# Ten row slots and five weight slots, with nine work areas in place of thirteen

## The edit

The row slots become ten and the ring's slots five, each of 8 KB per partition; the work areas become nine. The gated and normalised results of the first layer's mixer are written over one of their operands, their transposes and the scratch of the norms share areas that are no longer read, and the second layer's tiles are laid out anew. The transposed queries have an area of their own in each layer. The offset in the list of buffers keeps the first ring loads on the buffers that are free.

```diff
@@ -35,10 +35,10 @@
 QP = PICKS // QUARTERS
 GROUP = 4
 GROUPS = PICKS // GROUP
-ROWS = 9
+ROWS = 10
 ALL = 2 * GROUPS
 RING = 6
-W_SLOTS, W_SIZE = 4, 2048
+W_SLOTS, W_SIZE = 5, 2048
 LOWEST = -3.0e38
 MASKED = -1.0e30
 
@@ -168,7 +168,7 @@
         w_ring = sb("w_ring", [P, W_SLOTS, W_SIZE])
 
         rows = sb("rows", [P, ROWS, 2 * D])
-        work = sb("work", [P, 13, 1024])
+        work = sb("work", [P, 9, 1024])
         gain_ffn = sb("gain_ffn", [P, D])
 
         gm_row = sb("gm_row", [P, GM_G * GM_D])
@@ -223,22 +223,27 @@
 
         hT = area(0)
 
+
         gm_u, gm_v, qk, ret_v, gate, qkT = (area(i) for i in range(1, 7))
         sT, decayed = area(7)[:, 0:512], area(7)[:, 512:1024]
-        y = area(8, 2)
-        yT = area(10, 2)
-        ret_o, junk0 = qk, area(11)
-        state = area(12)
-
-        cn, cT, qr, qrT, qnT = (area(i) for i in range(1, 6))
-        att = area(6, 2).rearrange("p (h k) -> p h k", h=MH)
-        pT = area(3, 2)
-        att_o, oT = area(1), area(2)
-        knT = area(9, 2).rearrange("p (h k) -> p h k", h=MH)
-        vals = area(11, 2).rearrange("p (b n) -> p b n", b=BLOCKS)
-        junk = area(8)
-
-        qryT = area(7)[:, 0:512]
+        state = area(8)
+        ret_o = qk
+        y = [gm_u, ret_o]
+        yT = [gm_v, qkT]
+
+        junk0, junk9 = gate, qkT
+
+
+        cn, cT, qr = area(1), area(2), area(3)
+        qnT, qrT = area(0), area(1)
+        att = area(2, 2).rearrange("p (h k) -> p h k", h=MH)
+        pT = area(0, 2)
+        att_o, oT = area(2), area(3)
+        junk = area(4)
+        knT = area(5, 2).rearrange("p (h k) -> p h k", h=MH)
+        vals = area(7, 2).rearrange("p (b n) -> p b n", b=BLOCKS)
+
+        qryT = [area(7)[:, 0:512], area(4)[:, 0:512]]
         sc_rest = found = route_work[:, 0, :]
         cand = ones = route_work[:, 1, :]
         outs = [area(1), area(2)]
@@ -345,7 +350,7 @@
         n_first = 2 * len(IN_ORDER) + 8
         n_early = n_first + 8
         buffer_of = [i % (ROWS + W_SLOTS) if i < n_first else i - n_first + 2 if i < n_early
-                     else ROWS + (i - n_early + 1) % W_SLOTS for i in range(len(chunks))]
+                     else ROWS + (i - n_early + 3) % W_SLOTS for i in range(len(chunks))]
         last_in = [max(i for i in range(n_early) if buffer_of[i] == b) for b in range(ROWS)]
 
         def wait_chunk_used(eng, i):
@@ -461,7 +466,8 @@
                 for k in range(k0, k1):
                     if k % 4 == 0:
                         w = next_chunk()
-                    mm = nc.tensor.matmul(bank, actT[:, k * P:(k + 1) * P], w[:, k % 4, :],
+                    act = actT[k // KD] if isinstance(actT, list) else actT
+                    mm = nc.tensor.matmul(bank, act[:, k % KD * P:(k % KD + 1) * P], w[:, k % 4, :],
                                           start=k == first, stop=k == last, skip_group_check=True)
                 return mm
 
@@ -537,7 +543,7 @@
                 yield 12
                 pe.wait_ge(v_normed, u + 1)
                 for i in (2, 3):
-                    transposes(u, f"yT{i}", y[:, i * 512:(i + 1) * 512], 4)
+                    transposes(u, f"yT{i}", y[i // 2][:, i % 2 * 512:(i % 2 + 1) * 512], 4)
                 out0 = fill(u, "out0")
                 wait_evac(pe, u, "yT2", "yT3")
                 project_part(out0, yT, KD, 2 * KD, KD, KD - 1).then_inc(out_halves, 1)
@@ -688,7 +694,7 @@
                     wait_evac(pe, u, f"qT{i}")
                     bank = fill(u, f"sc{i}")
                     for j in range(2 * (h1 - h0)):
-                        last = nc.tensor.matmul(bank[:, j * P:(j + 1) * P], qryT[:, at_col + j * P:at_col + (j + 1) * P],
+                        last = nc.tensor.matmul(bank[:, j * P:(j + 1) * P], qryT[lay][:, at_col + j * P:at_col + (j + 1) * P],
                                                 keysT[:, lay * 2 + j % 2, :], start=True, stop=True)
                     last.then_inc(full_of(u, f"sc{i}"), 1)
 
@@ -844,10 +850,10 @@
                 yield 12
                 if u:
                     for i in (2, 3):
-                        scale_blocks(u, f"yT{i}", half(yT, i), G_RET + 4 * (i - 2), 4)
+                        scale_blocks(u, f"yT{i}", half(yT[1], i - 2), G_RET + 4 * (i - 2), 4)
                 yield 15
                 for i in (0, 1):
-                    evacuate(u, f"yT{i}", half(yT, i))
+                    evacuate(u, f"yT{i}", half(yT[0], i))
 
             def mixer1(u):
                 b = block_of(u)
@@ -909,7 +915,7 @@
                     h0 = steps_of(u)[i][0]
                     _, width = part(i)
                     at_col = h0 % QH * 2 * P
-                    evacuate(u, f"qT{i}", qryT[:, at_col:at_col + width], width=width)
+                    evacuate(u, f"qT{i}", qryT[lay][:, at_col:at_col + width], width=width)
 
                 def scores(i):
                     dst, width = part(i)
@@ -1121,12 +1127,12 @@
                 yield 9
                 wait_evac(dve, u, "ret_o0", "ret_o1", "in2", "in3")
                 mean_squares([ret_o[:, r * RV:(r + 1) * RV] for r in range(RH)]
-                             + [gm_v[:, g * GM_D:(g + 1) * GM_D] for g in range(GM_G)], junk0)
+                             + [gm_v[:, g * GM_D:(g + 1) * GM_D] for g in range(GM_G)], junk9)
                 yield 11
                 step_done(inverse_roots(rstd[:, 0:RH + GM_G]))
                 wait_evac(dve, u, "in8", "in9")
                 for r in range(RH):
-                    nc.vector.scalar_tensor_tensor(out=y[:, 1024 + r * RV:1024 + (r + 1) * RV], in0=ret_o[:, r * RV:(r + 1) * RV],
+                    nc.vector.scalar_tensor_tensor(out=y[1][:, r * RV:(r + 1) * RV], in0=ret_o[:, r * RV:(r + 1) * RV],
                                                    scalar=rstd[:, r:r + 1], in1=gate[:, r * RV:(r + 1) * RV],
                                                    op0=ALU.mult, op1=ALU.mult)
                 for g in range(GM_G):
@@ -1136,14 +1142,14 @@
                 last.then_inc(v_normed, 1)
                 if u == 0:
                     for i in (2, 3):
-                        scale_blocks(u, f"yT{i}", yT[:, i * 512:(i + 1) * 512], G_RET + 4 * (i - 2))
+                        scale_blocks(u, f"yT{i}", yT[1][:, (i - 2) * 512:(i - 1) * 512], G_RET + 4 * (i - 2))
                 yield 14
                 wait_evac(dve, u, "in0", "in1")
                 for i in range(2):
                     bank = wait_full(dve, u, f"mix{i}")
                     for j in range(2):
                         g = 2 * i + j
-                        last = nc.vector.scalar_tensor_tensor(out=y[:, g * GM_D:(g + 1) * GM_D], in0=bank[:, j * GM_D:(j + 1) * GM_D],
+                        last = nc.vector.scalar_tensor_tensor(out=y[0][:, g * GM_D:(g + 1) * GM_D], in0=bank[:, j * GM_D:(j + 1) * GM_D],
                                                               scalar=bsT[:, g:g + 1], in1=gm_u[:, g * GM_D:(g + 1) * GM_D],
                                                               op0=ALU.add, op1=ALU.mult)
                     last.then_inc(evac_of(u, f"mix{i}"), 1)
```

## What the kernel has to compute

```python
def peer(h, w_q, sub_keys, u_tab, v_tab):
    qry = (xt @ w_q).reshape(t, PEER_HEADS, 2, PEER_HALF)
    scores = jnp.einsum('thpd,pkd->thpk', qry, sub_keys)
    top_s, top_i = lax.top_k(scores, PEER_TOPK)
    ...
    experts = i1 * PEER_N_KEYS + i2
    gates = jax.nn.softmax(best_s, axis=-1)
    def block(inp):
        xb, eb, gb = inp
        act = gelu(jnp.einsum('td,thkd->thk', xb, u_tab[eb]))
        return jnp.einsum('thk,thkd->td', gb * act, v_tab[eb])

def reference(...):
    for layer in range(DEPTH):
        h = rmsnorm(x, norm_mix[layer])
        if layer % 2 == 0:
            x = x + gmlp_retention_mixer(h, ...)
        else:
            x = x + mla(h, ...)
        h = rmsnorm(x, norm_ffn[layer])
        x = x + peer(h, ...)
    return rmsnorm(x, final_norm)
```

## Baseline

| | |
|---|---|
| median of 3 runs | 1643.64 us (1643.04 to 1647.13) |
| profiled execution | 1642.72 us, span 1641.0 us |
| PE busy | 1300.3 us, 79% |
| DVE busy | 1089.7 us, 66% |
| POOL busy | 635.1 us, 39% |
| ACT busy | 334.9 us, 20% |
| HBM read | 656.77 MB, mean 401 GB/s over the span |
| gathers of rows | 512 issues, median 10.1 us from issue to landing |
| mean granted TensorE clock | 0.905 |

### One profiled run, no edit

How to read it: one execution, slowest core, us unless ns; L and a number is a source line. 1 busy time by engine, 2 the same in 40 slices (tenths; PEclk the granted TensorE clock), 3 DMA queues, 4 the chain that set the end, 5 groups by cost and what they waited for, 6 DMA issues and landing times. The chain is left out here.

```text
span 1641.0 us, 11102 instructions
## 1 busy us (share of the span) xinstructions
PE 1300.3 (79%) x3212; PEld 598.2 (36%) x3212; DVE 1089.7 (66%) x2496; ACT 334.9 (20%) x843; POOL 635.1 (39%) x529
## 2 busy tenths in 40 slices
PE   8998989577887695978798786888899676767765
PEld 3444434233343242533344242444344232223222
DVE  1117956795657695768647696777658696868665
ACT  0203221211212122131221122232222121122111
POOL 1002322243434544424343444434344454544552
PEclk9999999798898897988999897999999888989888
DMA  9975999999999999999999999999999999999995
GB/s 372 422 290 214 418 421 422 409 377 421 402 421 415 411 408 420 410 422 411 421 422 420 420 411 420 421 404 408 412 422 419 417 417 418 413 417 417 422 416 232
DMA packets 92060, 658.56 MB, mean 401 GB/s; under 512 B 10496, under 2 KB 10512, under 8 KB 13664
## 3 DMA queue, kind: packets, MB, share of 16 engines
q0 software_dynamic: 74432, 538.82, 79.8%
q1 hardware_dynamic: 17568, 119.04, 17.7%
HBM read 656.77 MB, written 1.05 MB: 401 GB/s over the span
## 5 line engine op out<-in xcount | busy, mean ns | idle before, releaser
L768 PE MATMUL moe<-rows,diag 128*128 128x512 f32 x1628 | 845.4, 676 | 314.8 <-ACT diag L999 314.5
L422 POOL DMA_INDIRECT rows<-in_peer_uv,experts x512 | 627.7, 1226 | 965.5 <-PE moe L768 557.1
L1360 DVE CUSTOM_DVE_ANT_0 rows<-rows,h 128x1024 f32<-128x1024 f32 x512 | 616.1, 1224 | 381.9 <-DMA rows<-in_peer_uv,experts 379.5
L768 PEld LDWEIGHTS moe<-rows,diag 128*128 128x128 f32 x1628 | 343.2, 217 | 792.1 <-issue 408.5
L464 PE MATMUL ring<-w_ring,work 128*128 128x512 f32 x552 | 242.9, 593 | 4.4 <-ACT work L798 2.0
L992 ACT ACTIVATE gelus<-dots 128x4 f32<-128x4 f32 x128 | 26.3, 206 | 994.5 <-DVE dots L1360 994.5
L999 ACT ACTIVATE diag<-ident,pick_w 128x128 f32<-128x128 f32 x407 | 132.9, 391 | 127.8 <-DVE pick_w L1371 127.8
L464 PEld LDWEIGHTS ring<-w_ring,work 128*128 128x128 f32 x552 | 103.8, 190 | 130.0 <-issue 127.9
L1341 DVE SCALAR_TENSOR_TENSOR x<-rows,pick_w,x 128x1024 f32<-128x1024 f32 x105 | 134.6, 1282 | 0.5
L464 PE MATMUL ring<-rows,work 128*128 128x512 f32 x200 | 90.1, 606 | 1.8 <-DVE work L1037 1.1
L464 PEld LDWEIGHTS ring<-rows,work 128*128 128x128 f32 x200 | 38.4, 195 | 48.0 <-issue 46.4
(11 more groups left out here) (129 smaller groups left out, 632.4 us busy)
## 6 DMA issues: line engine op xcount, KB each, us to landing
w_ring<-in_peer_w_q SPq DMA_DIRECT2D x25, 1024.0 KB, 9.1
w_ring<-in_hy_w_in SPq DMA_DIRECT2D x24, 1024.0 KB, 10.1
rows<-in_hy_w_in SPq DMA_DIRECT2D x16, 1024.0 KB, 26.1
w_ring<-in_hy_w_out SPq DMA_DIRECT2D x12, 1024.0 KB, 13.5
rows<-in_peer_uv,experts POOLq DMA_INDIRECT x512, 10.1
w_ring<-in_mla_w_out SPq DMA_DIRECT2D x8, 1024.0 KB, 14.3
rows<-in_peer_w_q SPq DMA_DIRECT2D x7, 1024.0 KB, 10.7
w_ring<-in_mla_w_down SPq DMA_DIRECT2D x8, 704.0 KB, 10.8
```

What stands on the lines that cost most here:

```text
L422: pool.indirect_dma_start(rows[:, slot, :], None, a["peer_uv"], bass.IndirectOffsetOnAxis(experts[:, u % 2, p:p + 1], 0)).then_inc(rows_la ...
L768: last = nc.tensor.matmul(moe[:, c * BANK:(c + 1) * BANK], diag[:, group % 2, k, :], rows[:, slot, D + c * BANK:D + (c + 1) * BANK], start ...
L1360: last = nc.vector.tensor_tensor_reduce(out=rows[:, slot, 0:D], in0=rows[:, slot, 0:D], in1=h[:], scale=1.0, scalar=0.0, op0=ALU.mult, op1 ...
```

## On the chip

Faster: a run takes 0.68% less time than it did.

The changed kernel takes 1632.4 us in the median of 6 runs (1629.97 to 1633.97), against 1645.12 us for the kernel before, which ran beside it. The ratio is 0.9932, with a 95% interval from 0.9917 to 0.9948: faster by 0.5 to 0.8%. Run again beside other kernels it came to 0.9937 [0.9924, 0.9949]. The kernel before had medians of 1641.6 to 1645.1 us in the three sittings, so kernels are compared by ratio from here on.

What follows compares the result with a forecast made beforehand. Once the first experts are named, DMA traffic was taken to bound the kernel, most slices moving about 420 GB/s. Sum: 1643.6 - 5.0 (chunks) - 10 (tenth row) = 1628.6 us; predicted 1629 us, between 1620 and 1639 us.

Steps and rivals of the forecast that it cites:

- Step 1: Dry stretch before the first gathers: two more weight chunks of unit 1 (2.1 MB) load there, saving 5.0 us, nearly certain.
- Step 2: Slices from 164 to 1600 us: a tenth row slot recovers 10 us of the 24 us of lacking traffic.
- the row term: The saving forecast for the tenth row slot where VectorE or TensorE release slots late: 10 us.
- the chunk term: The saving forecast for two weight chunks of unit 1 moved into the dry stretch: 5.0 us.
- The strongest way to end slower: At the four unit starts, more rows in flight delay weight chunks, projections and routing: about 1650 us; chance of slower 0.03.
- The tail: After the last row's landing: the same tail of about 17 us was said to stay.

## Looking back

### Why the prediction was right, and where its sum was too large

**The main cause.** The kernel is bound by its DMA traffic, and the change keeps the queues busier in two places without changing a byte: 658.56 MB in both, at a mean of 401 GB/s before and 404 GB/s after. The larger part is the tenth row in flight: with the change's other parts in place but at most nine rows in flight the kernel took 0.9991 of the time before, against 0.9932 and 0.9937 with ten, which is 8.9 to 9.7 us. The smaller part is the two weight chunks that are loaded while the experts are not yet known: holding them back cost 4.3 to 5.1 us (ratio 0.9963). With both undone the ratio was 0.9999 [0.9989, 1.0009], so nothing else contributes more than 1.8 us. The two losses exceed the gain of 10.3 to 11.2 us together; each is a difference of two ratios and known to about 3 us.

The kernels side by side, as ratios to the kernel before. In the middle column a slot is really taken away, a row slot in the upper line and a slot of the weight ring in the lower; elsewhere all slots are there and waits limit their use:

| | three chunks ahead | four chunks ahead | five chunks ahead |
|---|---|---|---|
| nine rows in flight | 0.9999 | 0.9984 | 0.9991 |
| ten rows in flight | 0.9963 | 0.9963 | 0.9932, 0.9937 |

**Step 1, the two chunks: right mechanism, price at the upper end.** The prediction read about 20 us of empty queues, from 120 to 140 us at 2 GB/s, and priced two chunks of 2.1 MB at 422 GB/s with 5.0 us. Afterwards 408 GB/s flowed from 120 to 130 us, 2.2 MB more had arrived by 160 us, and with ten rows in flight the two chunks were worth 4.3 to 5.1 us. It was called nearly certain, which was too bold: with nine rows in flight the same two chunks were worth only (0.9999 - 0.9991) x 1643 = 1.3 us. The traces suggest how part of the gain can be lost again. The chunks that went ahead no longer fill the queues at the start of the picks, where GpSimd waits for slots; traffic from 160 to 200 us was 383 GB/s with nine rows and five chunks ahead and 421 GB/s with three ahead. With ten rows and five chunks ahead it was 403 and 416 GB/s in two traces, and with nine row slots and four chunks ahead it was 422 GB/s. The difference between 1.3 and 4.3 to 5.1 us is about as large as the intervals of the ratios it is made of, so that the two parts help each other is possible and not shown.

**Step 2, the tenth row: right mechanism, term above what was measured.** The prediction took 10 us of the 24 us of traffic that the slices from 164 to 1600 us lack against 422 GB/s. The price of the row depends on which part is counted first: 5.9 us, (0.9999 - 0.9963) x 1643, with three chunks ahead, and 8.9 to 9.7 us with five. What those slices lack, added up in GB/s per slice, falls into two families of traces: 245, 232, 257 and 303 for the four kernels that have nine rows in flight (before, both undone, nine row slots with five ring slots, nine in flight with five chunks ahead), and 188, 163, 155 and 161 for the four with ten (the changed kernel twice, chunks held back, ten row slots with four ring slots). From 245 to 188 and 163 it falls by 57 and 82 GB/s, which times 41.0 us over 422 is 5.5 and 8.0 us of recovered traffic. What remains is what one more row does not cover. From 320 to 330 us the traffic rose from 366 to 424 GB/s; it was 422 to 424 in all four traces with ten rows and 321 to 366 in all four with nine. But from 340 to 350 us, with VectorE busy for 9.8 of 10 us, it only went from 324 to 327 GB/s. There GpSimd had waited 2.96 us for VectorE to release a slot when it issued at 343.39 us, issued the next at 345.56 us, and then waited 3.85 us for TensorE. In the kernel before, the same two waits took 2.96 and 4.28 us.

**The sum.** 5.0 + 10 = 15 us were forecast. The two ratios give 10.3 and 11.2 us on a base of 1643 us, and the medians beside each other 12.7 and 11.0 us. The direction and the range held. The excess of about 4 us is the row term (5.9 us) if the row is counted first, and the chunk term (1.3 us) if the chunks are. Averaged over the two orders the row is worth 7.6 us and the chunks 3.0 us, so both terms of 10 and 5.0 us come out too large; the runs do not decide between these readings.

**The reason against it that did not come.** The strongest way to end slower was that more rows in flight delay the weight chunks and with them the next unit's routing. TensorE's idle time before the projections from the weight ring was 4.4 us before and 3.7 us after, over the whole span, so the chunks still arrive in time. GpSimd waited for the experts of a unit only once in either trace, before the very first gather (116.9 and 117.3 us). Before the projections from the row slots TensorE's idle time rose from 1.8 to 4.5 us, but these come ahead of the first gather, which was issued at the same moment. The row gathers themselves do take longer to land, 12.5 us against 10.1 us in the median. That is no cost: it is a longer queue in front of the same rate.

**The tail.** A tail of about 17 us after the last row's landing was said to stay. It was 1641.0 - 1623.8 = 17.2 us before and 1631.6 - 1615.9 = 15.7 us after in one trace each. Nearly all of the difference is in the last 12 matmuls of the chain, which took 6.82 us before and 5.43 us after. The kernel with nine rows in flight and five chunks ahead also had 5.43 us, the one with ten row slots and four ring slots 6.87 us, and the one with both parts undone 7.13 us, so this does not follow the slots. It follows the clock granted to TensorE: from the start of these matmuls it was 1.00, the higher level of 2.4 GHz, in the traces with 5.43 us, while in the kernel before it read 0.55 and 0.59 from 1626 to 1628 and to 1630 us, between the levels of 1.2 and 2.4 GHz, after TensorE had been idle for 4 us with 1.00 granted. The shorter tail is thus not shown to be a gain of the change.

**With the Trainium skill.** The Trainium skill, "Perfetto Trace Analysis", section "Optimization Strategy", says that the same gap repeating on the engine that should be saturated can mean too little memory for the next tile. The traces here agree, with the DMA queues in the place of the engine: the dips at 408 and 378 GB/s in the eighth and ninth slice come back when the tenth row is taken out of use, and with it the same slices read 420 and 388. The Trainium skill, "DMA: Bandwidth & Descriptors", section "Where 436 GB/s comes from", puts the ceiling of the fabric at 435 GB/s. The full stretches here level off at 420 to 423 GB/s over 40 us, somewhat below it; this supports taking 422 GB/s as the rate to which a starved stretch can rise.

### What to carry to other kernels

In a kernel bound by its traffic, list the slices that lie below the plateau and ask for each whether the queues were short of buffers or of something to fetch; only the former pays for a buffer. Price a further slot by its own transfer time for each separate dip, and expect the deepest dips, where every slot waits for a busy engine, to stay. Loads moved into an idle stretch are worth at most their transfer time; look whether the stretch that they leave has something else in flight to fill the queues, as here the same two chunks measured 1.3 us with nine rows in flight and 4.3 to 5.1 us with ten, a difference at the edge of what the runs resolve. And where two terms of a sum work on the same traffic, ask whether each keeps its price when the other is there.

### What the runs showed of the hardware

The gathers' median time from issue to landing was 9.9 to 10.1 us in all kernels with nine rows in flight and 12.5 to 12.6 us in all with ten, at the same plateau of 422 GB/s. The step of 2.5 us equals the transfer time of one pick, 1.05 MB over 422 GB/s. The kernel that has ten row slots but only nine rows in flight has 10.0 us, so the number in flight sets it. A reader who takes the latency for a quality of the transfer would have called the faster kernel the worse one.
